# A decoder layer with a mixture of experts: eight weight slots in a true ring, loops over four experts, and biases outside the fp32 products

## The diff under test

The ring has eight slots of 2 MB. Chunk number i of the whole stream goes to slot i modulo 8, so six chunks an expert meet their slots again after 24 chunks, four experts; the loops of all engines go over four experts a turn. Expert 0 has slots 0 to 5; expert 1's second chunk is loaded into slot 7 in the router block and its first into slot 6 at the head of the loop block. The gate and up biases are loaded during the mixer in four copies of 32 rows each, and GpSimd splits them into bf16 parts stacked over the partitions; their product is bf16 with 128 rows. The down bias leaves the loop: the gates are transposed in the router block, and an fp32 product of gates and down biases opens the output banks in place of the zeros. The embedding's gate matrix and the final gain are loaded as the ring's last entries.

```diff
+QUAD = 4
+RING = (0, 4, 8, 12, 16, 20, 33, 43)
+NSLOT = len(RING)
...
+    c[:, C_PICK:C_PICK + E] = (p[:, None] % E == np.arange(E)[None, :]) & (p[:, None] // E != 1)
...
-        ring = [un(RUN * c, RUN).rearrange("p (k n) -> p k n", n=D) for c in range(NC)]
+        ring = [un(a, RUN).rearrange("p (k n) -> p k n", n=D) for a in RING]
...
+        bias_rest, bias_parts = (un(34), un(46)), un(39).bitcast(BF16).rearrange("p (m d) -> p m d", m=2)
+        bias_down = un(42)[0:E, :]
...
+                sp.wait_ge(s["scaled"], 4)
+                sp.wait_ge(s["phase_on"], 2)
+                sp.wait_ge(s["turn_done"], 2)
+                for m, b in enumerate(("exp_b_gate", "exp_b_up")):
+                    for r in range(P // E):
+                        sp.dma_start(bias_rest[m][r * E:(r + 1) * E, :], io[b]).then_inc(bias_in, 16)
+                sp.dma_start(bias_down, io["exp_b_down"]).then_inc(bias_in, 16)
...
+                G = nc.gpsimd
+                link = chain(pool, "bias_split")
+                pool.wait_ge(bias_in, 144)
+                pool.wait_ge(s["turned"], 6)
+                pool.wait_ge(s["bonus_ready"], 1)
+                for m in range(2):
+                    link(G.tensor_copy(bias_parts[:, m, :], bias_rest[m]))
+                    for a in (64, 96):
+                        o = slice(a, P)
+                        link(G.tensor_tensor(bias_rest[m][o], bias_rest[m][o], bias_parts[o, m, :], ALU.subtract))
+                        link(G.tensor_copy(bias_parts[o, m, :], bias_rest[m][o]))
...
+                    if t:
+                        act.wait_ge(s["bias_split"], 10)
...
-            for m, b in enumerate(("exp_b_gate", "exp_b_up", "exp_b_down")):
-                sp.dma_start(bias[0:E, m, :], io[b]).then_inc(s["bias_in"], 16)
 
             for c in (2, 3):
                 sp.dma_start(slot(c), chunk_src(c, 0)).then_inc(chunk_in[c], 16)
+            sp.dma_start(slot(7), chunk_src(1, 1)).then_inc(chunk_in[7], 16)
...
+            act.wait_ge(s["gates_turned"], 1)
+            nc.scalar.activation(gatesT, banks[5][0:E, 0:T], ACT.Copy).then_inc(s["gatesT_ready"], 1)
...
-            pe.wait_ge(s["y_ready"], 1)
-            pe.wait_ge(s["gT_ready"], 1)
+            pe.wait_ge(s["gates_ready"], 1)
+            for tile in range(TT):
+                last = nc.tensor.transpose(banks[5][0:E, tile * P:(tile + 1) * P], gates[:, tile, :], ident)
+            last.then_inc(s["gates_turned"], 1)
+            pe.wait_ge(s["gatesT_ready"], 1)
             for n in range(4):
                 if n < EARLY:
                     pe.wait_ge(s["ple_copied"], n + 1)
-                mm(banks[n][:, :], gT[:, 0, 0:P // 2].bitcast(BF16), y[:, 0:HF // 2].bitcast(BF16), True, False)
+                mm(banks[n][:, :], gatesT[:, n // 2 * P:(n // 2 + 1) * P], bias_down[:, n % 2 * HF:(n % 2 + 1) * HF], True, False)
...
-            n_all = count(sp)
+            n_quad = count(sp)
+            base = sp.value_load(nbase[0:1, 0:1], min_val=(E - QUAD) * NC, max_val=(MAX_PASS * E - QUAD) * NC)
+            sp.dma_start(slot(6), chunk_src(0, 1)).then_inc(chunk_in[6], 16)
+
+            def refill(used, i, e):
+
+                sp.wait_ge(s["chunks_used"], used + (i + 1))
+                sp.dma_start(slot(i % NSLOT), chunk_src((NSLOT + i) % NC, e)).then_inc(chunk_in[i % NSLOT], 16)
+
+            with sp.Fori(1, n_quad) as q:
+                for i in range(QUAD * NC):
+                    if i == 0 or (NSLOT + i) % NC == 0:
+                        e = sp.snap((QUAD * q + ((NSLOT + i) // NC - QUAD)) % E)
+                    refill(QUAD * NC * q - QUAD * NC, i, e)
+            for i in range(QUAD * NC - NSLOT):
+                refill(base, i, E - QUAD + (NSLOT + i) // NC)
+            wg = io["ple_w_gate"].rearrange("(c k p) n -> c p k n", p=P, k=RUN)
+            for c in range(2):
+                sp.wait_ge(s["chunks_used"], base + (QUAD * NC - NSLOT + c + 1))
+                sp.dma_start(ring[c][:, :, :], wg[c]).then_inc(chunk_in[c], 16)
+            sp.wait_ge(s["chunks_used"], base + (QUAD * NC - NC + 2))
             sp.dma_start(fg[:, :], io["final_g"].to_broadcast([P, D])).then_inc(t2["fg_in"], 16)
-            with sp.Fori(1, n_all) as n:
-                e = sp.snap(n % E)
-                for c in range(NC):
-
-                    sp.wait_ge(s["chunks_used"], (n - 1) * NC + c + 1)
-                    sp.dma_start(slot(c), chunk_src(c, e)).then_inc(chunk_in[c], 16)
-            wg = io["ple_w_gate"].rearrange("(c k p) n -> c p k n", p=P, k=RUN)
-            sp.wait_ge(s["gate_done"], n_all)
-            for c in range(2):
-                sp.dma_start(ring[c][:, :, :], wg[c]).then_inc(chunk_in[c], 16)
...
-                V.tensor_copy(pick[0:E, :], ident[0:E, bass.ds(e, 1)].to_broadcast([E, SLOTS])).then_inc(s["picked"], 1)
+                V.tensor_copy(pick, con[:, bass.ds(e + C_PICK, 1)].to_broadcast([P, SLOTS])).then_inc(s["picked"], 1)
...
+            def expert(q, n, place):
 
                 pe.wait_ge(s["xg_ready"], n + 1)
                 pe.wait_ge(s["actT_ready"], n + 1)
                 for m, (bank, done) in enumerate(((GATE, "gate_done"), (UP, "up_done"))):
                     for k in range(KD):
-                        c = (KD * m + k) // RUN
+                        j = place + (KD * m + k) // RUN
+                        c = j % NSLOT
                         if k % RUN == 0:
-                            pe.wait_ge(chunk_in[c], 16 * n + 16)
+                            pe.wait_ge(chunk_in[c], 16 * QUAD * NC // NSLOT * q + 16 * (j // NSLOT + 1))
                         for hf in range(2):
                             last = mm(bank[hf * 64:hf * 64 + 64, :], xg[:, k, :], ring[c][:, k % RUN, hf * HF:(hf + 1) * HF], k == 0, False)
                         if k % RUN == RUN - 1:
                             last.then_inc(s["chunks_used"], 1)
                     pe.wait_ge(s["picked"], n + 1)
                     for hf in range(2):
-                        last = mm(bank[hf * 64:hf * 64 + 64, :], pick[0:E, :], bias[0:E, m, hf * HF:(hf + 1) * HF], False, True)
+                        last = mm(bank[hf * 64:hf * 64 + 64, :], pick, bias_parts[:, m, hf * HF:(hf + 1) * HF], False, True)
...
+                        last = mm(YB[hf * 64:hf * 64 + 64, :], actT[:, k % 4, k // 4, :], ring[c][:, k % RUN, hf * HF:(hf + 1) * HF], k == 0, k == KD - 1)
                     if k % RUN == RUN - 1:
                         last.then_inc(s["chunks_used"], 1)
-                for hf in range(2):
-                    last = mm(YB[hf * 64:hf * 64 + 64, :], pick[0:E, :], bias[0:E, 2, hf * HF:(hf + 1) * HF], False, True)
-                last.then_inc(s["down_done"], 1)
+
+            with pe.Fori(0, n_quad) as q:
+                for place in range(QUAD):
+                    expert(q, QUAD * q + place, NC * place)
```

More of the change, by code:

```diff
@@ L65 @@
 C_E32 = C_TIME + T
-NCONST = C_E32 + E
+C_PICK = C_E32 + E
+NCONST = C_PICK + E
 PARAMS = {}
@@ L212, in layer @@
             "out_done", "x2_turned", "x2T_ready", "x2_ready", "x2_root",
-            "dve_chain", "act_chain")}
+            "dve_chain", "act_chain", "bias_split")}
         win_in = [sem("win_in_u0"), sem("win_in_u1")] + [x for n in "rkv" for x in [sem("win_in_" + n)] * 2]
@@ L217, in layer @@
         p_in = sem("p_in")
-        chunk_in = [sem(f"chunk_in{c}") for c in range(NC)]
+        bias_in = sem("bias_in")
+        chunk_in = [sem(f"chunk_in{c}") for c in range(NSLOT)]
         def chain(eng, name):
@@ L264, in slot @@
         def slot(c):
-            return un(RUN * c, RUN)
+            return un(RING[c], RUN)
         with nc.Block() as block:
@@ L1130, in _, with experts @@
                     mm(logits[0], x2T[:, k, 0:P], router[:, k, :], k == 0, k == KD - 1)
-        experts(nc, io, ctx, arena, con, par, banks, ring, slot, chunk_in, chunk_src, p_in, pT, wproj, router, x2T, logits, turn_x2, inv, xn, xres, parts, by_run, plain, x2)
-def experts(nc, io, ctx, arena, con, par, banks, ring, slot, chunk_in, chunk_src, p_in, pT, wproj, router, x2T, logits, turn_x2, inv, xn, xres, parts, by_run, plain, x2):
+        experts(nc, io, ctx, arena, con, par, banks, ring, slot, chunk_in, chunk_src, p_in, pT, wproj, router, x2T, logits, turn_x2, inv, xn, xres, parts, by_run, plain, x2, bias_parts, bias_down)
+def experts(nc, io, ctx, arena, con, par, banks, ring, slot, chunk_in, chunk_src, p_in, pT, wproj, router, x2T, logits, turn_x2, inv, xn, xres, parts, by_run, plain, x2, bias_parts, bias_down):
     def sb(name, shape, dt=F32):
@@ L1149, in experts @@
     HF = D // 2
-    bias = un(37, 3).rearrange("p (m d) -> p m d", m=3)
     y = un(40)[:, 0:HF]
@@ L1158, in experts @@
     actT = un(42)[:, HF:2 * HF].rearrange("p (h k s) -> p k h s", h=2, k=4)
[L1159 to L1174, removed]
@@ L1175, in experts @@
-    cnt = un(44)[:, 384:416]
-    cflag = un(44)[:, 416:424]
-    nexp = un(44)[:, 424:425].bitcast(I32)
```

(88 more changed lines are left out.)

## The program it belongs to

```python
def moe_ffn(h, ...):
    logits = hf @ router_w + router_b
    top_v, top_i = lax.top_k(logits, 4)
    gates = softmax(top_v)
    ...
    def run_block(e, toks, gw):                 # for each of 32 experts
        xb = hf[toks]
        gt = jnp.minimum(xb @ w_gate[e] + b_gate[e], 7.0)
        up = jnp.clip(xb @ w_up[e] + b_up[e], -7.0, 7.0)
        act = (up + 1.0) * gt * jax.nn.sigmoid(1.702 * gt)
        yb = act @ w_down[e] + b_down[e]        # three fp32 matrices of 1024 x 1024
        return yb * gw[:, None]
    ...
x = x + moe_ffn(rms_norm(x, norm_moe_g), ...)
x = x + (p @ ple_w_proj) * jax.nn.sigmoid(rms_norm(x, norm_ple_g) @ ple_w_gate)
return rms_norm(x, final_norm_g)
```

## The kernel as it stood

| what | value |
|---|---|
| time, median of 3 (lowest to highest) | 1210.81 us (1210.05 to 1214.21) |
| the profiled execution: time; span | 1214.19 us; 1212.4 us |
| TensorE products (PE) busy | 1155.2 us, 95% |
| VectorE (DVE), ScalarE (ACT), GpSimd (POOL) busy | 364.3, 206.8, 2.5 us |
| DMA | 429.39 MB, mean 354 GB/s over the span |
| instruction queues of the DMA | 0.39 MB and 0.04 MB |
| weight chunks, us from issue to landing | 21.8 (down) to 25.3 (up) |

### One profiled run, no edit

One profiled execution on the slowest core, in us unless ns is written; L12 is line 12 of the kernel. 1 busy time (PEld: TensorE's weight loads), 2 busy tenths in 40 slices (PEclk: granted clock), 3 DMA queues, 4 the chain that ended last, 5 costly groups with the idle time before them and its releaser, 6 DMA issues. The chain is left out here.

```text
span 1212.4 us, 19651 instructions
## 1 busy us (share of the span) xinstructions
PE 1155.2 (95%) x8382; PEld 504.9 (42%) x8382; DVE 364.3 (30%) x738; ACT 206.8 (17%) x311; POOL 2.5 (0%) x8
## 2 busy tenths in 40 slices
PE   6989999899999999999999999999999999999997
PEld 4779884533333333333333333333333333333343
DVE  5898925522112211212111111221111112121122
ACT  5490231400001000011000000000000000100023
POOL 0000000000000000000000000000000000000000
PEclk8999999899999999999999999999999999999999
DMA  9301172489999999999999999999999999999960
GB/s 324 120 2 37 42 318 109 170 331 428 429 430 427 430 428 429 428 429 428 430 428 428 430 427 430 428 429 428 429 428 430 429 428 430 427 430 428 429 251 35
DMA packets 44237, 429.39 MB, mean 354 GB/s; under 512 B 4816, under 2 KB 15440, under 8 KB 19632
## 3 DMA queue, kind: packets, MB, share of 16 engines
q1 hardware_dynamic: 44016, 428.43, 84.4%
q0 software_dynamic: 192, 0.52, 0.1%
HBM read 427.89 MB, written 1.05 MB: 354 GB/s over the span
## 5 line engine op out<-in xcount | busy, mean ns | idle before, releaser
L1190 PE MATMUL bank<-arena 128*64 128x512 f32 (+5 forms) x5388 | 921.3, 479 | 24.3 <-DMA arena<-in_exp_w_up 19.1
L1190 PEld LDWEIGHTS bank<-arena 128*64 128x64 f32 (+4 forms) x5388 | 317.5, 128 | 604.5 <-issue 543.0
L231 PE MATMUL bank<-arena 64*64 64x64 f32 (+7 forms) x2048 | 166.4, 266 | 14.3 <-ACT arena L334 8.9
L231 PEld LDWEIGHTS bank<-arena 64*64 64x64 f32 (+3 forms) x2048 | 132.6, 146 | 46.4 <-issue 31.6
L1364 ACT ACTIVATE arena<-arena 128x512 f32<-128x512 f32 x32 | 20.1, 630 | 516.5 <-DVE arena L1408 516.5
L1423 DVE COPY arena<-bank 128x512 f32<-128x512 f32 x32 | 22.1, 692 | 234.9 <-PE bank L1190 234.9
L1413 DVE TENSOR_SCALAR arena<-bank 128x512 f32<-128x512 f32 x32 | 22.1, 692 | 211.4 <-PE bank L1190 211.4
L1408 DVE TENSOR_SCALAR arena<-bank 128x512 f32<-128x512 f32 x32 | 22.1, 692 | 188.8 <-PE bank L1190 188.8
L1367 ACT ACTIVATE arena<-bank 128x256 f32<-128x256 f32 x32 | 12.3, 384 | 309.7 <-PE bank L1463 309.7
L1384 DVE TENSOR_TENSOR arena<-bank,par 128x512 f32<-128x512 f32 x33 | 22.8, 692 | 77.6 <-PE bank L1190 77.6
L1364 ACT ACT_TABLE_LOAD x32 | 41.1, 1283 | 3.4 <-PEq L1212 2.8
(11 more groups left out here) (268 smaller groups left out, 393.3 us busy)
## 6 DMA issues: line engine op xcount, KB each, us to landing
arena<-in_exp_w_gate SPq DMA_DIRECT2D x64, 2048.0 KB, 23.4
arena<-in_exp_w_down SPq DMA_DIRECT2D x64, 2048.0 KB, 21.8
arena<-in_exp_w_up SPq DMA_DIRECT2D x64, 2048.0 KB, 25.3
arena<-in_w_in SPq DMA_DIRECT2D x8, 1024.0 KB, 12.4
arena<-in_w_out SPq DMA_DIRECT2D x4, 1024.0 KB, 5.6
arena<-in_ple_w_gate SPq DMA_DIRECT2D x2, 2048.0 KB, 21.7
arena<-in_xT SPq DMA_DIRECT2D x1, 1024.0 KB, 6.4
arena<-in_lora SPq DMA_DIRECT2D x1, 1024.0 KB, 13.7
```

The costliest lines, as they stand in the source:

```text
L231: return nc.tensor.matmul(out, lhsT, rhs, start=start, stop=stop, skip_group_check=True)
L1190: return nc.tensor.matmul(out, lhsT, rhs, start=start, stop=stop, skip_group_check=True)
```

## Timing with the edit

Change in run time: -0.46%.

| | before | after |
|---|---|---|
| median of 10 runs, us (lowest to highest) | 1214.49 (1210.05 to 1226.27) | 1208.44 (1203.81 to 1210.78) |
| ratio after/before, 95% interval | | 0.9954 (0.9932 to 0.9975) |
| profiled execution, span, us | 1212.4 | 1202.0 |
| TensorE busy | 1155.2 us, 95% | 1076.2 us, 90% |
| DMA | 429.39 MB | 430.28 MB |

The change saves 0.46%, 5.6 us of 1214.5, with an interval of 3.0 to 8.3 us. The three runs of the kernel before that stand ahead of the prediction had a median of 1210.81 us; ten runs, those three among them, have 1214.49 us. The traced execution of the changed kernel is the fastest of its ten (1203.81 us), that of the kernel before lies near its median; so the two spans differ by more, 10.4 us, than the medians do.

What follows compares the result with a forecast made beforehand. The prediction took the weight stream to bound the expert loop. Stream ahead by 5.8 us net, plus 1 for dips and 1.7 behind the last chunk, gave 8.5 us, from 1210.8 to about 1202.5 us, range 1197 to 1208.

Steps and rivals of the forecast that it cites:

- the small dips of the stream: Early in the expert loop: deeper slots should remove small dips of the weight stream, about 1 us.
- The stream bounds the loop: Mid-loop: DMA engines always busy at 427 GB/s, 29.4 us an expert; TensorE work removed there mostly turns into waiting.
- The opening products delay the first refill by about 4 us: Ahead of the loop: gates' transpose, copy and four fp32 down-bias products make first gather and refill about 4 us later.
- The two slots fill the gap without a break of their own: At the loop's start: two more slots give 9.8 us of stream for the gap before the first refill.
- GpSimd at nothing: At the mixer's end: GpSimd's splitting of the biases runs beside it and was priced at nothing.
- 1.7 us behind the last chunk: Behind the last chunk: up bias falls from 1.00 to about 0.3 us and the down bias leaves, saving 1.7 us.
- The level: Whole kernel: the forecast started from 1210.8 us for the kernel before.
- The way to the other side: In the loop: instructions fetched again each round, TensorE stalls 16 us, 2 us beyond slack; about 1218 us; slower 0.10.

## Looking back

### Why the prediction missed its range

The prediction said 1202.5 us, in 1197 to 1208, from 1210.8: faster by 8.3 us. The kernel took 1208.44 us, with 1214.49 us before it: faster by 5.6 us by the ratio 0.9954. The direction held; the time lies 0.4 us outside the range.

The main cause of what was measured: two more 2 MB chunks, streamed while the kernel waits for its router and its first products, take 9.6 us off the time; with their loads held back until the first chunk was used, the kernel took 1217.3 us, a ratio of 1.0033 instead of 0.9954. Some 5 us of that are given back ahead of the loop by the down bias: with zeros opening the output banks again, and the down bias left out, the kernel took 1201.8 us, a ratio of 0.9910, 5.3 us less. Each of these two differences is good to some 3 us.

The steps that failed are three terms of the sum: the opening products, set at 4 us and measured at 4.6 us in the traces before and after; GpSimd's splitting of the biases, set at nothing and measured at 1.4 us; and the small dips of the stream, set at 1 us and measured at 0.3 us. Term by term the traces give -9.9 (two slots) - 0.3 (dips) + 4.6 (opening) - 1.8 (behind the last expert's second up chunk) + 1.4 (GpSimd) = -6.0 us, where -8.5 had been forecast; the measured interval is -8.3 to -3.0 us.

- **The stream bounds the loop: right.** Mid-loop it brings 428 GB/s where it brought 427, though TensorE's busy time in 29 us fell from 28.05 to 25.60 us. From the first load that a used chunk allows to the last expert's second up chunk it takes 894.7 us with eight chunks under way ahead, and 904.6 to 904.9 us with six, whether TensorE does the fp32 bias products in the loop (before) or not.
- **The opening products delay the first refill by about 4 us: the step was right, and too small.** It was priced by four fp32 products at full clock, 3.7 us. They took 6.46 us, since TensorE's granted clock was 0.71 and then 0.50 (1.2 GHz) under them, after the waits of the router block. The first refill came 26.86 us after the router block's start instead of 22.25 us, 4.6 us later; in the three other traces with these products it came 5.9 to 7.4 us later than before, as the clock stayed low under the first chunk's products too. By the timed runs the opening costs 5.3 us; in the one trace with zeros the clock was low under the first chunk's products, and the refill came only 2.2 us sooner than in the trace of the change.
- **The two slots fill the gap without a break of their own: there was a break, but it cost nothing by itself.** The load of the seventh slot stands behind the same barrier as the loop, and was issued at 241.0 us; the stream fell to 344 and 147 GB/s in the two stretches of 4 us from 236 us, before it ran low again ahead of the first refill. With zeros opening the banks the first break was gone and the second deeper, and from the first refill to the last expert's second up chunk it took 894.7 us either way. The two slots were worth 9.9 us there (904.6 us with their loads held back), as priced. The dips were not: with these loads held back the eight-slot ring was 0.3 us ahead of the kernel before (904.6 and 904.9 us), where 1 us had been forecast.
- **GpSimd at nothing: wrong.** With the biases only cast to bf16 and not split, VectorE's four scalings took 1.11 us instead of 3.64, TensorE's output product ran through instead of waiting 1.16 us for them, and the mixer's end came 1.44 us sooner, both at full clock. The Trainium skill's page "SBUF — State Buffer", section "SBUF: two separate sides", says that GpSimd and VectorE take turns on a shared port pair, which the first holds for its whole instruction, when VectorE has two inputs in SBUF or a mode that uses both ports. The trace agrees: the addition of two tiles went from 0.69 to 1.10 us, while the reciprocal, with one input, took 3.35 us beside GpSimd and without it. The cost depends on what TensorE does: with the splitting kept and fp32 pairs put back into the loop, TensorE's clock was 0.76 and 0.82 in that stretch, it did not wait, and the mixer's end came no later than in the kernel before at the same clock (28.57 and 28.63 us from VectorE's last operation with a bank).
- **1.7 us behind the last chunk: right.** 17.86 us became 16.07 us, 0.79 by the bf16 bias pair and 1.00 by the missing down bias.
- **The level.** The range was placed on three runs with a median of 1210.81 us; ten runs of that kernel have 1214.49 us. The time moves with how long TensorE's clock is low: among the ten runs of the changed kernel the span goes from 1202.0 us at a mean granted clock of 0.991 to 1209.0 us at 0.985, and in two traces of nearly the same mixer the router block began at 221.8 and 225.3 us. The forecast difference on the ten runs' level would have given 1206.2 us, and the measured ratio on the three runs' level 1205.2 us, both inside the range: it took the level, which was chance, and the failed terms together to leave it.
- **The way to the other side, that a loop body of four experts is fetched again each round: it did not happen.** The instruction queues moved 0.46 and 0.06 MB against 0.39 and 0.04, and in the loop TensorE waits for weight chunks: once the lead is used up an expert takes 29.4 us from refill to refill, the time of six chunks at 428 GB/s.

The biases' leaving the fp32 products is not idle in the loop either. With three fp32 pairs an expert put back the kernel took 1214.9 us, 6.6 us more than the whole change. 2.45 us of it lie behind the last expert's second up chunk, and 2.9 us between the first refill and that chunk, most of it where the ring first fills: there the stream fell to 380 and 396 GB/s as it waited for slots. Those pairs stood beside the bf16 ones, and made an expert's round 28.7 us from refill to refill in the first experts, more than the 28.2 us of the kernel before (25.3 us in the changed one), so this is an upper bound on what the removal is worth. What stays open is how much of a run's time is the clock's: only one execution of each kernel was traced.

### What to carry to other kernels

Where a weight stream bounds a loop, a further buffer is worth the idle stream it fills before the loop, here 4.9 us for 2 MB, and hardly anything in the steady state (0.3 us). What counts beyond that is when the first used buffer lets the first refill go: a load that came late, but ahead of that refill, cost nothing. Work moved out of such a loop into the block ahead of it can cost more than it frees: 5.3 us there, good to some 3 us, against 1.8 us behind the last chunk. Price TensorE work in a block full of waits by the clock that rows of that block show, and give GpSimd's tile operations a price where VectorE is on the path beside them.

### What the runs showed of the hardware

- GpSimd's fp32 subtraction of 1024 elements a partition took 2.12 to 2.13 us on 64 partitions and as long on 32, except where VectorE's addition of two tiles ran beside it (2.45 and 2.49 us): the partitions made no difference.
- Where VectorE's addition of two tiles and GpSimd's work overlapped, the one that started second paid in these traces. The addition, 0.69 us alone, took 1.28 us when GpSimd's subtraction had been under way; where the addition began 0.19 us ahead it took 0.69 us, and the subtraction 2.49 us.
- TensorE's stretch at 1.2 GHz around the loop's start came in every traced kernel, but of different length and place: under the opening products (6.46 us instead of 3.68), under the first chunk's products (10.4 us from the first gather to the first refill instead of 7.5), or under both (6.03 us and 9.26 us with the fp32 pairs put back).
